# The first linear layer fed in pairs of modulation columns, and the recurrence's factors in two parts

## The diff under test

The slabs of `ada_w` are loaded as pairs: two shift columns' slab, then the matching scale slab. Each modulation product goes to four groups of 32 output rows, and four small products against a matrix of ones (`PICK`) sum and turn them. After each pair, VectorE writes its four columns of `MOD`, the sample's part of h, and the splits of two channel blocks of the first half. The first four query tiles are computed by weight half: the products with unit 0 first, those with unit 1 after them. GpSimd waits for the first half of h before it splits unit 1. In branch A, `a_factors` of the next pair is called for factors 0 to 4 after the even chunk and for 5 to 7 after the odd chunk's masks.

```diff
@@ -349,7 +349,9 @@
     C9 = sb("c9", o_ + 1024, [D], parts=9)
     PRMR = sb("prmr", o_ + 2048, [P], parts=60)
     CSTR = sb("cstr", o_ + 2176, [W], parts=32)
-    MODR = sb("mod_rows", O_F + 16384, [2 * D], parts=9)
+    MODR = sb("mod_rows", O_CS, [2, 256])
+    PICK = sb("pick_rows", O_CS + 512, [9])
+    CT32 = sb("ct32", O_CS + 528, [8, 32])
     GROW = sb("gate_rows", O_F + 8192, [D], parts=9)
     GBI = sb("gate_bias", O_F + 8192 + 1024, [D], parts=9)
     CT = sb("ct", O_F + 20224 + 1536, [8, 9])
@@ -658,16 +660,20 @@
         for i in range(8):
             if i >= 4:
                 sp.wait_ge(e("ada_used"), i - 3)
-            sp.dma_start(ADW[:, i % 4], adv[:, :, 256 * i:256 * i + 256]).then_inc(adw_in[i % 4], 16)
-            if i < 4:
-                sp.dma_start(XIN[:, i], xv[:, i]).then_inc(ld["x"], 16)
-            elif i < 7:
-                load_half((i - 4) // 2, (i - 4) % 2)
+            c = D * (i % 2) + 256 * (i // 2)
+            sp.dma_start(ADW[:, i % 4], adv[:, :, c:c + 256]).then_inc(adw_in[i % 4], 16)
+            if i == 1:
+                for t in range(4):
+                    sp.dma_start(XIN[:, t], xv[:, t]).then_inc(ld["x"], 16)
+            if i == 3:
+                load_half(0, 0)
+            if i == 5:
+                load_half(0, 1)
+        load_unit(1)
         for i in range(4, 8):
             sp.dma_start(XIN[:, i], xv[:, i]).then_inc(ld["x2"], 16)
         sp.wait_ge(e("ada_used"), 8)
         sp.dma_start(CC, const_c).then_inc(ld["cc"], 16)
-        load_half(1, 1)
         sp.wait_ge(act3.full, 16)
         for i in range(4):
             sp.dma_start(ADG[:, i], adv[:, :, 2 * D + 256 * i:2 * D + 256 * i + 256]).then_inc(adw_in[i], 16)
@@ -909,6 +915,8 @@
             n[0] += 1
 
         for u in range(6):
+            if u == 1:
+                pool.wait_ge(e("h_ready"), 1)
             split_unit(u)
 
         for i in range(2 * NT):
@@ -1041,26 +1049,17 @@
             if i >= 2:
                 pe.wait_ge(e("mod_row"), i - 1)
             for k in range(8):
-                last = mm(ps[0:9, 4 + i % 2, 0:256], lhsT=CT[:, k, :], rhs=ADW[:, i % 4, k, :], start=(k == 0), stop=(k == 7))
+                g = slice(32 * (k % 4), 32 * (k % 4) + 32)
+                last = mm(ps[g, 4 + i % 2, 0:256], lhsT=CT32[:, k, :], rhs=ADW[:, i % 4, k, :], start=(k < 4), stop=(k >= 4))
             last.then_inc(e("ada_used"), 1)
 
-        def modulation_columns(i):
-            pe.wait_ge(e("mod_row"), i + 1)
-            for j in (2 * i, 2 * i + 1):
-                last = nc.tensor.transpose(ps[:, 6, 9 * j:9 * j + 9], MODR[:, P * j:P * j + P], ID[0:9, 0:9])
+        def modulation_columns(pair):
+            pe.wait_ge(e("mod_row"), 2 * pair + 2)
+            for x in range(2):
+                for y in range(2):
+                    j = 8 * x + 2 * pair + y
+                    last = mm(ps[:, 6, 9 * j:9 * j + 9], lhsT=MODR[:, x, P * y:P * y + P], rhs=PICK, start=True, stop=True)
             last.then_inc(e("cols_psum"), 1)
-
-        for i in range(8):
-            modulation(i)
-            if i:
-                modulation_columns(i - 1)
-        modulation_columns(7)
-
-        pe.wait_ge(ld["x"], 5 * 16)
-        for d in range(8):
-            dc = slice(P * d, P * d + P)
-            last = nc.tensor.transpose(ps[:, 7, 320 + 8 * d:328 + 8 * d], XS[:, dc], ID[0:8, 0:8])
-        last.then_inc(e("cols_psum"), 1)
 
         def x_columns(hf, d):
 
@@ -1069,13 +1068,17 @@
                 last = nc.tensor.transpose(ps[:, b, P * t:P * t + P], XIN[:, 4 * hf + t, P * d:P * d + P], ID)
             last.then_inc(act3.full, 1)
 
-        for d in range(8):
-            x_columns(0, d)
-        pe.wait_ge(ld["x2"], 4 * 16)
-        pe.wait_ge(hraw_ring.free, 1)
-        for d in range(4):
-            x_columns(1, d)
-        pe.wait_ge(e("h_ready"), 1)
+        for pair in range(4):
+            modulation(2 * pair)
+            modulation(2 * pair + 1)
+            if pair == 0:
+                pe.wait_ge(ld["x"], 5 * 16)
+                for d in range(8):
+                    last = nc.tensor.transpose(ps[:, 7, 320 + 8 * d:328 + 8 * d], XS[:, P * d:P * d + P], ID[0:8, 0:8])
+                last.then_inc(e("cols_psum"), 1)
+            x_columns(0, 2 * pair)
+            x_columns(0, 2 * pair + 1)
+            modulation_columns(pair)
 
         def tok_cols(t):
             return slice(0, P) if t == 0 else slice(NS + P * (t - 1), NS + P * t)
@@ -1092,20 +1095,34 @@
                 last = nc.tensor.transpose(ps[:, 6 + b, P * i:P * i + P], QRTOK[:, P * i:P * i + P], ID)
             last.then_inc(tr.full, 1)
 
+        def q_half(t, b, half):
+            return split_product(ps[:, b, 256 * half:256 * half + 256], wslot(half), H, range(8), slice(0, 256), tok_cols(t), False)
+
+        weights(0)
+        q_bank = [p1.acquire(pe) for t in range(4)]
+        pe.wait_ge(hraw_ring.free, 6)
+        split_product(ps[:, q_bank[0], 0:256], wslot(0), H, range(6), slice(0, 256), tok_cols(0), False, final=False)
+        pe.wait_ge(e("h_ready"), 1)
+        split_product(ps[:, q_bank[0], 0:256], wslot(0), H, range(6, 8), slice(0, 256), tok_cols(0), False, first=False)
+        for t in range(1, 4):
+            q_half(t, q_bank[t], 0)
         weights(1)
         for t in range(9):
+            if t == 5:
+                pe.wait_ge(e("h_ready"), 2)
+            if t == 0:
+                pe.wait_ge(ld["x2"], 4 * 16)
+            if t < 2:
+                for d in range(4 * t, 4 * t + 4):
+                    x_columns(1, d)
+            if t < 4:
+                q_half(t, q_bank[t], 1).then_inc(p1.full, 1)
+            else:
+                b = p1.acquire(pe)
+                q_half(t, b, 0)
+                q_half(t, b, 1).then_inc(p1.full, 1)
             if t == 2:
                 drain(act3)
-            if t == 5:
-                pe.wait_ge(e("h_ready"), 2)
-            b = p1.acquire(pe)
-            for half in range(2):
-                last = split_product(ps[:, b, 256 * half:256 * half + 256], wslot(half), H, range(8),
-                                     slice(0, 256), tok_cols(t), False)
-            last.then_inc(p1.full, 1)
-            if t < 2:
-                x_columns(1, 4 + 2 * t)
-                x_columns(1, 5 + 2 * t)
             if t >= 2:
                 transpose_q(t - 1)
         pe.wait_ge(p1.full, 9)
@@ -1662,9 +1679,10 @@
         st(A(LN[:, 16:20], LN[:, 16:20], ACT.Exp, scale=-1.0))
         st(A(LN[:, 16:20], LN[:, 16:20], ACT.Ln, bias=1.0), e("lam_ln"))
 
-        act.wait_ge(e("mod_ready"), 1)
         def h_rows(hf, d):
 
+            if hf == 0 and d % 2 == 0:
+                act.wait_ge(e("mod_ready"), d // 2 + 1)
             s = hraw_ring.acquire(act)
             b = act3.take(act) + 4 * hf
             st(A(HRAW[:, s], ps[:, b, :], ACT.Identity, bias=MOD[:, d, 8:9], scale=MOD[:, 8 + d, 8:9]), act3.free)
@@ -2073,31 +2091,46 @@
         st(cp(PRM, ps[:, 7, 0:60]))
         st(cp(POST, ps[:, 7, 448:512]))
         st(cp(CST, ps[:, 7, 64:192].rearrange("p (j c) -> p j c", j=4)))
-        st(cp(CT, ps[:, 7, 192:264].rearrange("p (k c) -> p k c", k=8)), e("ct_ready"))
+        st(V.memset(CT32, 0.0))
+        st(cp(CT, ps[:, 7, 192:264].rearrange("p (k c) -> p k c", k=8)))
+        st(cp(CT32[:, :, 0:9], CT), e("ct_ready"))
+        st(tt(PICK, ID[:, 0:9], ID[:, 32:41], ADD))
+        st(tt(PICK, PICK, ID[:, 64:73], ADD))
+        st(tt(PICK, PICK, ID[:, 96:105], ADD))
         v.wait_ge(e("lam_ln"), 1)
         st(ts(LN[:, 20:24], PRM[:, 56:60], -1.0, 0.0, MUL, MAX))
         st(tt(LN[:, 20:24], LN[:, 20:24], LN[:, 16:20], ADD))
         st(V.tensor_scalar_mul(C8[:, 0:4], LN[:, 20:24], -LRU_C))
         st(V.tensor_scalar_mul(C8[:, 4:8], LN[:, 20:24], LRU_C), e("prm8_ready"))
         st(V.tensor_scalar_mul(PRM[:, 24:28], PRM[:, 24:28], 0.25))
-        for i in range(8):
-            v.wait_ge(e("ada_used"), i + 1)
-            st(cp(MODR[:, 256 * i:256 * i + 256], ps[0:9, 4 + i % 2, 0:256]), e("mod_row"))
-        v.wait_ge(e("cols_psum"), 9)
-        st(tt(MOD[:, 0:16, :], ps[:, 6, 0:144].rearrange("p (j c) -> p j c", c=9), bc(PRM[:, 0:16].unsqueeze(2), [P, 16, 9]), ADD))
-        st(V.tensor_scalar_add(MOD[:, 8:16, :], MOD[:, 8:16, :], 1.0), e("mod_ready"))
-        v.wait_ge(e("cols_psum"), 10)
-        st(tt(HRS, ps[:, 7, 320:384].rearrange("p (d b) -> p d b", d=8), MOD[:, 8:16, 0:8], MUL))
-        st(tt(HRS, HRS, MOD[:, 0:8, 0:8], ADD))
-        st(cp(H[0][:, :, 0:8], HRS))
-        st(tt(H[1][:, :, 0:8], HRS, Hf[0][:, :, 0:8], SUB))
-        for hf in range(2):
+        def h_split(hf, d):
             hc = slice(NS + 512 * hf, NS + 512 * hf + 512)
-            for d in range(8):
-                s = hraw_ring.take(v)
-                st(cp(H[0][:, d, hc], HRAW[:, s]))
-                st(tt(H[1][:, d, hc], HRAW[:, s], Hf[0][:, d, hc], SUB), hraw_ring.free)
-            st.mark(e("h_ready"))
+            s = hraw_ring.take(v)
```

(40 more changed lines are left out.)

## The computation

```python
shift, scale, gate = jnp.split(c @ ada_w + ada_b, 3, axis=-1)   # ada_w: 1024 x 3072
h = x * (1.0 + scale[:, None]) + shift[:, None]                 # D_MODEL = 1024
... = jnp.split(h @ w_in, splits, axis=-1)                      # cq: 512 of the columns

# branch A, HGRN2, 4 heads of 128 x 128
def step(S, xs):
    qi, ki, vi, gi = xs
    b = jnp.cumsum(gi, axis=2)
    inter = jnp.einsum('bhtk,bhkv->bhtv', qi * jnp.exp(b), S)
    diff = b[:, :, :, None, :] - b[:, :, None, :, :]
    decay = jnp.exp(jnp.where(causal, diff, -jnp.inf))
    att = jnp.sum(qi[:, :, :, None, :] * ki[:, :, None, :, :] * decay, axis=-1)
    intra = jnp.einsum('bhts,bhsv->bhtv', att, vi)
    b_last = b[:, :, -1:, :]
    S_new = jnp.exp(b_last[:, :, 0, :])[..., None] * S + jnp.einsum('bhsk,bhsv->bhkv', ki * jnp.exp(b_last - b), vi)
    return S_new.astype(S.dtype), inter + intra
```

## The kernel as it stood

| what | us |
|---|---|
| median of 3 runs | 1767.51 (1761.74 to 1770.32) |
| the profiled execution | 1766.25 |
| span of the profiled execution | 1764.5 |
| TensorE matmul busy in it | 1612.6 (91%) |
| VectorE busy in it | 904.4 (51%) |
| ScalarE busy in it | 562.2 (32%) |
| GpSimd busy in it | 466.8 (26%) |

### Its profile

How to read it: one execution, slowest core, us unless ns; L and a number is a source line. 1 busy time by engine, 2 the same in 40 slices (tenths; PEclk the granted TensorE clock), 3 DMA queues, 4 the chain that set the end, 5 groups by cost and what they waited for, 6 DMA issues and landing times.

```text
span 1764.5 us, 30522 instructions
## 1 busy us (share of the span) xinstructions
PE 1612.6 (91%) x11996; PEld 1418.7 (80%) x11996; DVE 904.4 (51%) x1431; ACT 562.2 (32%) x1111; POOL 466.8 (26%) x461
## 2 busy tenths in 40 slices
PE   7899988988888899999989999899899999999997
PEld 3798975666666777888879998898788988899997
DVE  1651366666653123332322358687874366457587
ACT  0312134545542223332311244445253458000100
POOL 2012101000002212111112256676564213125500
PEclk9999999999998999999999999899899999999999
DMA  9321120000003434444324311211121211543422
GB/s 303 133 62 49 26 85 1 1 1 1 1 1 84 131 110 125 113 112 118 92 80 144 97 37 49 59 40 63 37 86 57 58 26 50 181 163 128 166 85 84
DMA packets 162433, 142.89 MB, mean 81 GB/s; under 512 B 50902, under 2 KB 152306, under 8 KB 161522
## 3 DMA queue, kind: packets, MB, share of 16 engines
q1 hardware_dynamic: 153298, 127.20, 23.8%
q10 hardware_dynamic: 8992, 13.74, 2.3%
HBM read 115.62 MB, written 29.40 MB: 82 GB/s over the span
## 4 chain that ended last, share of the span: by engine, by line
PE 47%; DVE 8%; SPq 6%; ACT 4%; issue 3%; DMA 1%; POOL 1%; ACTq 0%; DVEq 0%; POOLq 0%
PE ps L1016 38%; DVE xq L2429 2%; SPq L744 2%; SPq L733 2%; PE ps L1498 2%; ACT xq L1934 1%; DVE att L2443 1%; SPq L754 1%; PE ps L1392 1%; DMA nvr<-cs 1%; PE ps L1313 1%; PE ps L1493 1%; PE ps L1587 1%; PE ps L1528 0%; PE ps L1349 0%
## 5 line engine op out<-in xcount | busy, mean ns | idle before, releaser
L1016 PE MATMUL ps<-w_hi,h_hi 128*128 128x256 f32 x792 | 228.0, 288 | 5.9 <-DVEq L151 3.0
L1016 PE MATMUL ps<-w_lo,h_hi 128*128 128x256 f32 x792 | 223.3, 282 | 0.0
L1016 PE MATMUL ps<-w_hi,h_lo 128*128 128x256 f32 x792 | 223.1, 282 | 0.0
L1016 PE MATMUL ps<-h_hi,w_hi 128*128 128x344 f32 x600 | 199.5, 332 | 6.2 <-POOL w_lo L908 1.7
L1016 PE MATMUL ps<-h_lo,w_hi 128*128 128x344 f32 x600 | 193.6, 323 | 0.0
L1016 PE MATMUL ps<-h_hi,w_lo 128*128 128x344 f32 x600 | 193.0, 322 | 0.0
L1016 PE MATMUL ps<-h_hi,wg_hi 128*128 128x344 f32 x432 | 146.2, 338 | 14.3 <-ACT gate_stage L1807 13.4
L1016 PEld LDWEIGHTS ps<-w_hi,h_hi 128*128 128x128 f32 x792 | 150.2, 190 | 8.0 <-DVEq L151 3.4
L1016 PEld LDWEIGHTS ps<-w_hi,h_lo 128*128 128x128 f32 x792 | 150.2, 190 | 0.0
L1016 PEld LDWEIGHTS ps<-w_lo,h_hi 128*128 128x128 f32 x792 | 150.2, 190 | 0.0
L907 POOL CAST w_hi<-w_raw 128x1024 fp32r<-128x1024 f32 (+1 forms) x48 | 53.0, 1105 | 345.6 <-DMA w_raw<-in_w_in 157.3
(11 more groups left out here) (454 smaller groups left out, 3621.9 us busy)
## 6 DMA issues: line engine op xcount, KB each, us to landing
w_raw<-in_w_in SPq DMA_DIRECT2D x46, 512.0 KB, 5.2
sgm<-gate_spill SPq DMA_DIRECT2D x22, 516.0 KB, 6.1
gate_spill<-gate_stage ACTq DMA_DIRECT2D x54, 172.0 KB, 2.4
w_raw<-in_w_in SPq DMA_DIRECT2D x34, 256.0 KB, 4.6
adw<-in_ada_w SPq DMA_DIRECT2D x8, 1024.0 KB, 11.2
pgc<-in_cache_nsa_kv SPq DMA_DIRECT2D x128, 64.0 KB, 2.4
pg<-in_cache_nsa_kv SPq DMA_DIRECT2D x64, 128.0 KB
w_raw<-in_w_branch SPq DMA_DIRECT2D x12, 512.0 KB, 5.9
```

The lines of the kernel that those rows point to most:

```text
L1016: last = mm(out, lhsT=l, rhs=r, start=(first and i == 0 and j == 0), stop=(final and i == n - 1 and j == 2), skip_group_check=joint)
```

## Timing with the edit

Run time stayed within half a per cent, down by 0.28%.

| kernel | median us | ratio to the kernel before, 95% interval |
|---|---|---|
| before (20 runs) | 1766.62 (1758.73 to 1774.08) | 1 |
| with the change (20 runs) | 1762.78 (1755.11 to 1769.31) | 0.9972 (0.9959 to 0.9985) |

The change makes the kernel faster by 0.28%, which is 0.0028 x 1766.6 = 4.9 us. The profiled execution of the changed kernel took 1759.67 us with a span of 1757.9. So of the 14 us that the prediction summed up, a third arrived.

What follows compares the result with a forecast made beforehand. The prediction took a serial chain before the large products, in the first 75 us, as the bound the change acts on. It summed 1767.5 - 12 (start) - 2 (recurrence) to near 1754 us, range 1746 to 1763.

Steps and rivals of the forecast that it cites:

- The first large product some 12 us sooner: Start of the kernel: six of eight blocks leave the serial chain, h whole near 51 us, 12 us sooner.
- the last slab's product: Last modulation weights at the start: product starts 1.5 us sooner, near 42.6 us, and still takes 3.62 us.
- GpSimd's late split of the second weight unit: First query tiles: the split of unit 1 begins only after h, but four tiles of half-width products cover it.
- The clock that was to recover earlier: TensorE's clock, 0.84 from 54 to 75 us, may recover earlier, for 1 to 2 us.
- TensorE is dense behind this point, so the gain should reach the end: After the first large products: the start's gain should last to the kernel's end, 11 to 12 us.
- I count 2 us gained: Recurrence: shorter wait for the odd chunk's masks, against delayed factors of the next pair, gains 2 us.
- The rival of the prediction: Recurrence: late factors cost one more microsecond for each of 12 pairs; with late weight split 1772 us; no own chance given.
- the late weight split: First query tiles, within the rival: the weight split comes late as well, towards 1772 us; no separate size given.

Runs made afterwards that it cites:

- The head's part alone: The whole change against the kernel before, but with all eight recurrence factors left in one piece behind the even chunk; 1757.35 us, ratio 0.9960.

## Review

### Why the prediction was wrong

**The main cause.** The two parts of the change work against each other. The head's part alone made the kernel 7.0 us faster (1757.35 us, ratio 0.9960, 0.9944 to 0.9975). Dividing the recurrence's factors alone made it 7.8 us slower (1771.83 us, ratio 1.0044, 1.0027 to 1.0060). Together they gave 0.9972, which is 4.9 us faster. The two effects don't simply add up: their sum would be 0.8 us slower, and part of the 7.8 us lies in work that the division doesn't touch. The loss sits mainly in one place: with only each head's last pair of factors left in one piece, the rest of the change as it is, the kernel took 1752.38 us (ratio 0.9944, 0.9923 to 0.9965), twice the gain of the change. In the traces the recurrence, from its first level product to its last, took 296.2 us with every pair divided, with and without the head's part, and 293.6 us in the kernel before, 291.1 with the head's part alone and 289.9 with the last pair in one piece.

**"The first large product some 12 us sooner" was right.** The first half of h was forecast whole near 51 us, and the full products start at 51.34 us where they started at 63.08. The gate's modulation product, the first work behind the query tiles that both kernels share, starts 11.0 us sooner. Two terms differ inside it: the last slab's product takes 1.94 us, not 3.62, in its form with four groups of output rows and in spite of a clock granted at 0.50, and its start moved by 1.1 us, not 1.5. GpSimd's late split of the second weight unit was covered, as forecast; in a kernel that made TensorE wait for h's first half and then for this split, the wait was 10.9 us and the whole gain of the head was gone (1766.17 us, ratio 1.0000). The clock that was to recover earlier did so, 1.00 instead of 0.84 from 54 to 75 us, but it was 0.92 instead of 1.00 from 12 to 54 us.

**"TensorE is dense behind this point, so the gain should reach the end" was too large a term.** The prediction let all of the head's 12 us reach the end. Of the 11.4 us by which the head's part leads at the gate product, 7.0 us (4.4 to 9.9) are left in the median. Its granted clock is lower: 0.9678 in the mean of 11 runs, against 0.9717 in 17 of the kernel before on the same chip, which is 0.0322 x 1756.9 - 0.0283 x 1764.1 = 6.6 us more of full-clock work lost. Not all of that costs time. In the one trace of each kernel, the low clock of the head's part stands largely ahead of 60 us (0.89 there, 0.11 x 60 = 6.6 us, against 0.01 x 60 = 0.6 us), where TensorE still waits for weights in part. The stretch from the gate product to the recurrence, the same work in all kernels, took 925.5 us with the head's part and 922.8 before, but also 925.5 with the divided factors alone, so that loss is not shown to come from the head's part. How the remaining 4 us are shared between clock and scatter stays open. That the idle time ahead of the first product had paid for clock is not borne out: with an added 10.9 us of it the clock was 0.9658 (0.9708 in the kernel before beside it), and not back at the kernel before's.

**"I count 2 us gained" in the recurrence had the wrong sign, and this is the step that failed most.** The prediction saw that the odd chunk's masks would come sooner, and that the next pair's factors would come later, and took the first to be worth more. The masks' wait did go, from 8.7 us to nothing. But TensorE needs all eight factors before the next chunk, and these now ended behind the odd chunk's masks and sum. All waits for VectorE in the recurrence rose from 16.6 to 20.7 us, and 16.3 of them stand ahead of the seventh chunk of each head, where the kernel before waited 8.1 us. In the second and fourth heads, where it did not wait at all, the late factors now run beside GpSimd's work on the sample states: in the fourth, two operations of 0.29 us took 4.23 us, and TensorE waited 4.65 us. In the first and third heads it is the early factors that take long, beside a weight split and the first operation on the states (five took 5.73 us in the first head). The kernel before had that collision too, so moving three factors behind the masks did not remove it. Without that work on the states the four waits shrank from 16.3 to 9.5 us. They did not vanish, since a weight split ran in its place in the fourth head, so the share of the order alone stays open. The Trainium skill, page "SBUF — State Buffer", section "Who interferes with whom", says that a VectorE instruction with two SBUF inputs contends with a GpSimd instruction that reads SBUF; the trace agrees: of the two factors of 4.23 us the second started at 1321.5 and ended at 1323.86 us, just behind the GpSimd operations that ended at 1321.30 and 1323.71.

**The rival of the prediction was the right mechanism at the wrong size.** It let three factors behind the odd chunk's masks cost a microsecond for each of 12 pairs. They cost mainly in the last pair of each head: with the factors' division alone the waits rose by 4.3 us in all. The rival's 1772 us also hold some 4.5 us that the late weight split would add, without a working. A long wait also has a second price that the prediction left out: after the wait of 4.65 us, TensorE's clock was granted at 0.50 (1.2 GHz) for the next 4 us. But the kernel before paid it behind its own wait of 6.00 us (0.50 from 1262 to 1267 us), and the clock over the recurrence was 0.95 in both. With the factors divided alone the mean clock of the whole kernel fell from 0.9717 to 0.9700, 3.2 us more of full-clock work lost; its trace shows no lower clock in the recurrence (0.96), so why it fell is open. The Trainium skill, page "TensorE: Matmul & The Clock Gate", section "What's actually happening", says that activity releases the throttle; the trace agrees at this place, with 1.00 in the same stretch where the wait was missing. But a low stretch also came without a wait: with the head's part alone TensorE was busy for 30.70 of the 31 us from 1300 to 1331 at 1.00, and its clock was 0.50 from 1332 to 1335 us.

### What to carry to other kernels

When work is divided to let something urgent pass, look at the last piece as well as the first: its consumer waits for the whole set, and its new neighbours on the other engines are part of its price. Ask of each VectorE operation with two inputs what GpSimd does at its new time; the minimum and maximum of one group (0.29 and 2.44 us here) say what a collision costs. A gain proved at one point of the trace is to be followed to the end by a few landmarks that both kernels share, and two changes in one should be timed apart, since one can hide the other.

### What the runs showed of the hardware

- The scatter between runs of one kernel goes with TensorE's clock. In the 20 runs of the changed kernel, time and mean granted clock have a correlation of -0.95, in 23 and 17 runs of the kernel before -0.81 and -0.57; the changed kernel's fastest run, 1755.11 us, had 0.972 and the slowest, 1769.31 us, had 0.961.
- More idle time did not give a higher clock afterwards. With the head's part alone the mean was 0.9678 (0.9717 in the kernel before beside it), with the added idle pause of 10.9 us 0.9658 (0.9708 beside it). The first product took 0.55 us after the pause and 0.56 us without it, at a clock of 0.50, so it shows no cost of the pause; in the trace of the whole change it took 0.37 us, at 1.00.
- The same modulation product of 256 columns took 3.62 us with 9 output rows, at a granted clock of 1.00 (44 to 48 us). With its eight blocks going to four groups of 32 output rows in turn it took 1.07 us at 1.00 (31 to 35 us) and 1.94 us at 0.50 (40 to 46 us).
